# A hybrid decoder layer on eight cores: output projection and routing with the sample tile first, routing cut into pieces, row lists built by one-hot matmuls

## The diff under test

- Constants: the fill of the routing table in DRAM, for which the stage waited, is no longer there; it is issued in `proj`.
- w_out is loaded (with the cast) in the second last slot of the prompt mixers, into the place of w_in, which has then been used.
- `proj`: the sample tile is tile 0. LayerNorm is in another form: VectorE does (t - mean) * g1 in one pass, ScalarE the product with the inverse deviation; GpSimd adds b1. ScalarE copies both halves of the transposed rows; the transposes come two tiles after the product instead of three.
- Routing: three batches (7, 6, 4 tiles), each cut into pieces that stand one per step between the tiles; the first two lie beside later tiles.
- Row lists of full and shared units: per tile and choice a one-hot matrix of ranks (128 x 256) is multiplied with rows that hold partition and tile number in the expert's column, summed over all tiles in PSUM; `moe` needs no table for them. The table is for floating units only, it is written three indirect DMAs a step, and the last batch's are issued in `moe` behind the first gathers.
- Expert 1's weights are loaded at the end of `proj`, since their place holds x and b1 before; `w_flt0` and two of the `ys` buffers take places in the old w_in region.

```diff
--- before.py
+++ after.py
...
-        p.iota(none[:], pattern=[[0, TROW * NE]], base=EMPTY, channel_multiplier=0).then_inc(*mask_made.did("none"))
...
-        s.wait_ge(*mask_made.at("none"))
-        s.dma_start(out=k.tbl.rearrange("(p c) o -> p (c o)", p=128), in_=none[:]).then_inc(*k.tbl_fill.did())
-        s.wait_ge(*k.tbl_fill.at(1))
...
+            if s == NT - 2:
+                p.wait_ge(*pe_a.at("k", NT - 1))
+                p.wait_ge(*pe_w.at("c11", NST - 1))
+                p.dma_start(out=k.w_out_bf, in_=k.w_out.rearrange("(c p) n -> p c n", p=128)).then_inc(*k.wo_in.did())
...
-TILES = [(i, 128 if i < NT else N) for i in range(NT + 1)]
-BATCHES = [(0, 4, 128), (4, 8, 128), (8, 12, 128), (12, 16, 128), (16, 17, N)]
+TILES = [(q, 128 if q else N) for q in range(NT + 1)]
+BATCHES = [(0, 7), (7, 13), (13, NT + 1)]
 NROW = NE * TROW
+LISTS = FIX + 4 * REST
+STEP = [BATCHES[0][1] + 1, BATCHES[1][1] + 1, BATCHES[1][1] + 9]
+
+
+def first_row(q):
+    return (q - 1) * 128 if q else SEQ
+
+
+def mix_tile(q):
+    return q - 1 if q else NT
...
+def scatter(p, k, q, j, last):
+
+    n = TILES[q][1]
+    p.indirect_dma_start(k.tbl, bass.IndirectOffsetOnAxis(ap=k.posi[:n, j, q:q + 1], axis=0), k.tokid[:n, q:q + 1], None,
+                         bounds_check=last, oob_is_err=False).then_inc(*k.tok_out.did())
...
-    w_out_bf = sb("w_out_bf", [128, 8, D], BF16)
-    g1 = sb("g1", [128, D])
-    b1 = sb("b1", [128, D])
+    w_out_bf = k.w_out_bf
+    g1 = k.w_reg[:, 8 * D + 2 * 6144:8 * D + 2 * 6144 + 2 * D].bitcast(F32)
     mixT = [sb(f"mixT{i}", [128, 8, 128], BF16) for i in range(2)]
-    xf = [sb(f"xf{i}", [128, D]) for i in range(2)]
+    xf = [k.wb[1].bitcast(F32)[:, i * D:(i + 1) * D] for i in range(2)]
+    b1 = k.wb[1].bitcast(F32)[:, 2 * D:3 * D]
...
+    rank_bank = k.b[1][:].bitcast(F32)
+    fix_list = k.f[5][:, 0:2 * NE]
+    quad_list = k.f[5][:, 2 * NE:4 * NE]
+
...
+    def pe_x1(t, q):
+        t.wait_ge(*pool_o.at(f"b1{q}"))
+        if q == 0:
+            t.wait_ge(*dve_c.at("x0"))
+        for hf in range(2):
+            if q:
+                t.wait_ge(*act_o.at(f"x{'ab'[hf]}{q - 1}"))
+            for c in range(4):
+                kc = hf * 4 + c
+                ins = t.transpose(out=k.f[2 + hf][:, c * 128:(c + 1) * 128], in_=k.x1[:, q, kc * 128:(kc + 1) * 128],
+                                  identity=k.idf[:])
+            ins.then_inc(*pe_o.did(f"x{'ab'[hf]}{q}"))
...
+    def pe_ranks(t, b):
+        lo, hi = BATCHES[b]
+        t.wait_ge(*dve_x.at("m", b))
+        t.wait_ge(*dve_m.at("add", hi - 1))
+        if b:
+            t.wait_ge(*dve_p.at("s2", b - 1))
+        for q in range(lo, hi):
+            o = rank_bank[:, (q - lo) * 32:(q - lo + 1) * 32]
+            t.matmul(o, lhsT=k.mb_cur[:], rhs=k.m16[:, q, :], start=True, stop=False)
+            ins = t.matmul(o, lhsT=k.ones_bf[:], rhs=k.msum[:, q, :], start=False, stop=True)
+        ins.then_inc(*pe_k.did("rk"))
+
+    def thirds(b):
+
+        lo, hi = BATCHES[b]
+        return [range(i, min(i + 3, hi)) for i in range(lo, hi, 3)]
+
+    def pe_lists(t, b, tiles):
+        lo, hi = BATCHES[b]
+        for q in tiles:
+            n = TILES[q][1]
+            for j in range(2):
+                t.wait_ge(*dve_h.at(f"o{q}{j}"))
+                h = hot[(2 * q + j) % 6]
+                first, final = q == 0 and j == 0, q == NT and j == 1
+                rhs = r_V[:n, j, q - lo].rearrange("p a e -> p (a e)")
+                if first:
+                    t.matmul(k.f[5][:, 0:4 * NE], lhsT=k.ones_bf[:], rhs=k.msum[:, 0, :].unsqueeze(1).to_broadcast([128, 4, NE]),
+                             start=True, stop=False)
+                t.matmul(fix_list, lhsT=h[:n, 0:FIX], rhs=rhs, start=False, stop=False)
+                t.matmul(quad_list, lhsT=h[:n, FIX:LISTS], rhs=rhs, start=False, stop=final).then_inc(*pe_l.did(f"o{q}{j}"))
...
+        pe_mix(t, 0)
+        for s in range(STEP[-1] + 10):
+            if 2 <= s <= NT + 2:
+                pe_x1(t, s - 2)
+            if s + 1 <= NT:
+                pe_mix(t, s + 1)
             if s <= NT:
-                i, n = TILES[s]
-                if i:
-                    t.wait_ge(*act_o.at(f"mt{i - 1}"))
-                for c in range(8):
-                    ins = t.transpose(out=k.b[0][:, c * 128:c * 128 + n], in_=k.mix_all[:n, i, c * 128:(c + 1) * 128],
-                                      identity=k.idb[:n, :n])
-                ins.then_inc(*pe_o.did(f"mt{i}"))
-            if 0 <= s - 3 <= NT:
-                i, n = TILES[s - 3]
-                t.wait_ge(*pool_o.at(f"b1{i}"))
+                pe_y(t, s)
+            for b in range(len(BATCHES)):
+                if s == STEP[b] + 4:
+                    pe_ranks(t, b)
+                for i, tiles in enumerate(thirds(b)):
+                    if s == STEP[b] + 7 + i:
+                        pe_lists(t, b, tiles)
+            if 2 <= s <= NT + 2:
+                pe_logits(t, s - 2)
...
+    def act(a):
+        act_mix(a, 0)
+        for s in range(STEP[-1] + 10):
+            if 2 <= s <= NT + 2:
+                q = s - 2
                 for hf in range(2):
-                    if i:
-                        t.wait_ge(*(dve_o if hf else act_o).at(f"x{'ab'[hf]}{i - 1}"))
-                    for c in range(4):
-                        kc = hf * 4 + c
-                        ins = t.transpose(out=k.f[2 + hf][:, c * 128:c * 128 + n], in_=k.x1[:n, i, kc * 128:(kc + 1) * 128],
-                                          identity=k.idf[:n, :n])
-                    ins.then_inc(*pe_o.did(f"x{'ab'[hf]}{i}"))
+                    a.wait_ge(*pe_o.at(f"x{'ab'[hf]}{q}"))
+                    if q:
+                        a.wait_ge(*pe_o.at(f"lg{q - 1}"))
+                    a.copy(out=x1Tf[:, hf * 4:hf * 4 + 4, :], in_=k.f[2 + hf][:].rearrange("p (k t) -> p k t", k=4)).then_inc(
+                        *act_o.did(f"x{'ab'[hf]}{q}"))
+            if s + 1 <= NT:
+                act_mix(a, s + 1)
+            if 2 <= s <= NT + 2:
+                q, n = TILES[s - 2]
+                if q >= 2:
+                    a.wait_ge(*xh_out[q % 2].at(q // 2))
+                a.copy(out=xh[q % 2][:n, :], in_=k.x1[:n, q, :]).then_inc(*act_o.did(f"bf{q}"))
...
+                a.activation(out=tb[q % 2][:n, :], in_=tb[q % 2][:n, :], func=AF.Copy, scale=m[:n, 1:2]).then_inc(
+                    *act_o.did(f"id{q}"))
+            for b, (lo, hi) in enumerate(BATCHES):
+                m = hi - lo
+                if s == STEP[b]:
                     a.wait_ge(*dve_x.at("t4", b))
-                    a.activation(out=r_t4[:n, 0:m, :], in_=r_t4[:n, 0:m, :], func=AF.Exp).then_inc(*act_x.did("g"))
+                    a.activation(out=r_t4[:, 0:m, :], in_=r_t4[:, 0:m, :], func=AF.Exp).then_inc(*act_x.did("g"))
+                if s == STEP[b] + 2:
                     a.wait_ge(*dve_x.at("dx", b))
-                    a.activation(out=r_s[:n, 8, 0:m], in_=r_s[:n, 8, 0:m], func=AF.Exp).then_inc(*act_x.did("x"))
-
-    def pick(v, n, m, src, width, cand, mx, mn, q, oh, j):
-
-        bc = lambda ap: ap.unsqueeze(2).to_broadcast([n, m, width])
-        io = k.iota8[:n, 0:width].unsqueeze(1).to_broadcast([n, m, width])
+                    a.activation(out=r_s[:, 8, 0:m], in_=r_s[:, 8, 0:m], func=AF.Exp).then_inc(*act_x.did("x"))
...
+    def route_hot(v, b, tiles):
+        lo, hi, m, sc = views(b)
         v.wait_ge(*dve_p.own())
-        v.scalar_tensor_tensor(out=pos[:n, :, lo:hi], in0=k.E_[:n, :, lo:hi], scalar=float(TROW * 128),
-                               in1=k.R_[:n, :, lo:hi], op0=ALU.mult, op1=ALU.add).then_inc(*dve_p.did("p"))
-        v.wait_ge(*dve_p.own())
-        v.tensor_scalar(out=posi[:n, :, lo:hi], in0=pos[:n, :, lo:hi], scalar1=float(PAD - 1), scalar2=None, op0=ALU.add).then_inc(
-            *dve_p.did("pi"))
-
-    pos = sb("pos", [128, 2, NT + 1])
+        v.wait_ge(*dve_x.own())
+        if b == 0:
+            v.wait_ge(*dve_c.at("slot"))
+        for q in tiles:
+            for j in range(2):
+                i = 2 * q + j
+                if q >= 3:
+                    v.wait_ge(*pe_l.at(f"o{q - 3}{j}"))
+                v.tensor_scalar(out=hot[i % 6][:], in0=slot_b[:], scalar1=k.R_[:, j, q:q + 1], scalar2=None,
+                                op0=ALU.is_equal).then_inc(*dve_h.did(f"o{q}{j}"))
+
+    def read_lists(v):
+        v.wait_ge(*pe_l.at(f"o{NT}1"))
+        v.tensor_copy(out=low[:], in_=fix_list[:, 0:NE]).then_inc(*dve_l.did("lo"))
+        for j in range(4):
+            r = slice(j * REST, (j + 1) * REST)
+            ins = v.tensor_copy(out=lowq[r, :], in_=quad_list[r, 0:NE].rearrange("p (q j) -> p q j", j=4)[:, :, j])
+        ins.then_inc(*dve_l.did("lq"))
+        v.wait_ge(*dve_l.own())
+        v.scalar_tensor_tensor(out=k.ufix[:], in0=fix_list[:, NE:2 * NE], scalar=128.0, in1=low[:], op0=ALU.mult,
+                               op1=ALU.add).then_inc(*dve_l.did("fix"))
```

(140 more changed lines are left out.)

431 lines of the change are left out of this document (191 added, 240 removed).

## The program it belongs to

```python
proj = x @ w_in
...
mix = jnp.concatenate([o_attn, o_gdn], axis=-1) @ w_out
x = layer_norm(DEEPNORM_ALPHA * x + mix, ln1_g, ln1_b)
x = layer_norm(DEEPNORM_ALPHA * x + hier_moe(x, w_router_group, w_router_expert, w_gate, w_up, w_down), ln2_g, ln2_b)

def hier_moe(x, w_router_group, w_router_expert, w_gate, w_up, w_down):
    ...
    g_prob = jax.nn.softmax((xt @ w_router_group).astype(jnp.float32), axis=-1)
    g_top_p, g_top = lax.top_k(g_prob, 1)                 # 4 groups
    e_logits = (xt @ w_router_expert)...reshape(n, N_GROUPS, EXPERTS_PER_GROUP)   # 4 x 8
    e_sel = e_logits[jnp.arange(n), g_top[:, 0]]
    e_top_p, e_top = lax.top_k(jax.nn.softmax(e_sel, axis=-1), TOP_K)   # 2 of 8
    e_top_p = e_top_p / jnp.sum(e_top_p, -1, keepdims=True)
    expert_id = g_top * EXPERTS_PER_GROUP + e_top
    gates = g_top_p * e_top_p
    combine = jnp.sum(jax.nn.one_hot(expert_id, N_EXPERTS) * gates[..., None], axis=1)
    h = jax.nn.silu(jnp.einsum('nd,edf->nef', xt, w_gate)) * jnp.einsum('nd,edf->nef', xt, w_up)
    h = h * combine[..., None]
    y = jnp.einsum('nef,efd->nd', h, w_down)
```

## The kernel as it stood

| | before |
|---|---|
| device time, median of 3 | 1755.12 us (1741.96 to 1769.19) |
| profiled execution, its own time | 1759.73 us |
| its span, slowest core | 1758.3 us (cores: 1702.0 to 1758.3) |
| PE / DVE / ACT / POOL busy | 64% / 46% / 45% / 32% |
| chain that ended last | PE 39%, DVE 16%, issue 16%, DMA 13%, ACT 10% |

### Profiler output for the unedited kernel

One profiled execution on the slowest core, in us unless ns is written; L12 is line 12 of the kernel. 1 busy time (PEld: TensorE's weight loads), 2 busy tenths in 40 slices (PEclk: granted clock), 3 DMA queues, 4 the chain that ended last, 5 costly groups with the idle time before them and its releaser, 6 DMA issues.

```text
span 1758.3 us, 33148 instructions; the slowest of 8 cores (1702.0 to 1758.3 us)
## 1 busy us (share of the span) xinstructions
PE 1122.4 (64%) x10522; PEld 712.1 (40%) x10522; DVE 802.2 (46%) x1956; ACT 786.6 (45%) x1665; POOL 554.6 (32%) x574
## 2 busy tenths in 40 slices
PE   0145267878777877877866276662666667775574
PEld 0123135556555655655554244432322333332231
DVE  1213646565656565757553256653312111211177
ACT  1131056656565556656554143330333344443376
POOL 3133232322223232323221123334512222332466
PEclk9955579888888888888887698885778889998898
DMA  8923389965656565654584454330377777665685
GB/s 141 237 30 96 96 98 116 112 82 69 75 67 87 63 79 69 81 69 68 70 65 5 99 166 140 97 84 10 103 249 242 257 262 245 220 254 201 237 274 182
DMA packets 100352, 228.47 MB, mean 130 GB/s; under 512 B 40883, under 2 KB 50132, under 8 KB 94776
## 3 DMA queue, kind: packets, MB, share of 16 engines
q0 software_dynamic: 52000, 90.91, 34.6%
q1 hardware_dynamic: 44440, 94.54, 18.4%
q10 hardware_dynamic: 3744, 40.90, 6.7%
HBM read 285.76 MB, written 108.37 MB: 224 GB/s over the span
## 4 chain that ended last, share of the span: by engine, by line
PE 39%; DVE 16%; issue 16%; DMA 13%; ACT 10%; POOL 2%; another core or an unknown queue 2%; ACTq 1%; DVEq 1%; POOLq 1%; SPq 0%
PE pf L2550 6%; DMA xg<-x1h,ufix 5%; DVE cb L1506 3%; PE pf L2140 3%; PE pb L1051 3%; PE pb L2532 2%; PE pf L1164 2%; PE pf L1178 2%; DMA xg<-x1h,uflt 2%; DMA w_st<-w_in 1%; PE pf L1117 1%; DMA w_out_bf<-w_out 1%; PE pf L1171 1%; PE pf L1259 1%
## 5 line engine op out<-in xcount | busy, mean ns | idle before, releaser
L1506 DVE SCALAR_TENSOR_TENSOR cb<-gT,cw,cb 128x256 f32<-128x256 f32 x288 | 167.3, 584 | 71.5 <-ACT cb L1319 50.0
L2688 DVE TENSOR_TENSOR hh<-pf,sg 128x256 bf16<-128x256 f32 x72 | 30.6, 425 | 292.2 <-ACT sg L2629 227.0
L2140 PE MATMUL pf<-w_out_bf,mixT 128*128 128x512 bf16 (+1 forms) x272 | 74.7, 437 | 73.7 <-ACT mv L2179 28.0
L2607 ACT COPY xTu<-pb 128x1024 bf16<-128x1024 bf16 x72 | 73.0, 1014 | 101.5 <-PE pb L2532 92.8
L1051 PE MATMUL pb<-xT,w_in_bf 128*128 128x256 bf16 x768 | 110.4, 292 | 11.9 <-issue 8.6
L2798 POOL DMA_INDIRECT w_flt<-w_pack,idxw x30 | 30.1, 1004 | 218.8 <-PE pf L2593 191.4
L2532 PE MATMUL pb<-idb,xg 128*128 128x128 bf16 x576 | 53.0, 240 | 56.7 <-DMA xg<-x1h,ufix 45.3
L1051 PEld LDWEIGHTS pb<-xT,w_in_bf 128*128 128x128 bf16 x768 | 73.6, 104 | 35.8 <-issue 22.9
L1164 PE MATMUL pf<-PT 64*64 64x64 f32 x1024 | 48.3, 237 | 46.9 <-ACT PT L1413 43.5
L2140 PEld LDWEIGHTS pf<-w_out_bf,mixT 128*128 128x128 bf16 (+1 forms) x272 | 28.9, 111 | 115.0 <-issue 94.5
L2532 PEld LDWEIGHTS pb<-idb,xg 128*128 128x128 bf16 x576 | 44.1, 151 | 64.9 <-issue 58.9
(11 more groups left out here) (567 smaller groups left out, 3142.5 us busy)
## 6 DMA issues: line engine op xcount, KB each, us to landing
y_buf<-ys SPq DMA_DIRECT2D x72, 512.0 KB
wb_own<-w_pack ACTq DMA_DIRECT2D x14, 1536.0 KB, 17.3
mix_all<-w_pack ACTq DMA_DIRECT2D x12, 1536.0 KB, 19.3
w_pack<-w_gate POOLq DMA_DIRECT2D x32, 512.0 KB, 20.8
w_pack<-w_up POOLq DMA_DIRECT2D x32, 512.0 KB, 23.2
w_pack<-w_down POOLq DMA_DIRECT2D x32, 512.0 KB, 25.6
w_st<-w_in SPq DMA_DIRECT2D x8, 1412.0 KB, 14.0
xf<-x_p SPq DMA_DIRECT2D x16, 512.0 KB, 4.8
```

The costliest lines, as they stand in the source:

```text
L1506: v.scalar_tensor_tensor(out=cb[:, c, :], in0=gT[:, c, j:j + ST], scalar=k.cw[:, j, c:c + 1], in1=cb[:, c, :], op0=ALU.mult, op1=ALU.add). ...
L2140: ins = t.matmul(k.f[half][:n, :], lhsT=mixT[i % 2][:, c, 0:n], rhs=w_out_bf[:, c, half * 512:(half + 1) * 512], start=c == 0, stop=c == 7)
L2607: a.copy(out=xT[u % 2][:], in_=k.b[u % 2][:].rearrange("p (k t) -> p k t", k=8)).then_inc(*act_u.did(f"x{u}"))
```

## On the chip

New time over old: 0.9644, so faster.

The changed kernel takes 1688.26 us (median of 10 runs), the kernel before beside it 1750.7 us: 62 us less, a ratio of 0.9644 (95% interval 0.9593 to 0.9695), which as an interval of the gain is 53 to 71 us. It is faster. Some executions of every kernel fall into a slower state of the chip, and all ratios here compare fast executions with fast ones.

What follows compares the result with a forecast made beforehand. The prediction put the routing stage wholly on the path. Its terms 21 + 37 + 18 + 10 - 6 = 80 us took 1755 to 1675 us; it named 1677 us, range 1650 to 1706.

Steps and rivals of the forecast that it cites:

- The main mechanism: Projection (routing) stage, wholly on the path: the w_out wait and the stalls from routing and table writes go; 21 and 37 us.
- Entry of the projection stage: Before the first w_out product: the 24.70 us load wait moves into the mixers, only x rows (some 4 us) remain; gain 21 us.
- Tiles: First to last w_out product: stalls go, undisturbed period stays 7.2 us; 160 us becomes 123 at 7.7 a tile; gain 37 us.
- Way to the experts: Last w_out product to first gathered rows on TensorE: 67.7 us becomes 49; gain 18 us.
- Start: Constants stage: the 14.95 us wait for the table fill goes; w_in loads still bound what follows; gain 10 us.
- Experts: Expert stage: GpSimd issues eight late table writes ahead of further gathers; about 6 us given back.
- The rival that the experts give everything back: Expert stage: late writes and late expert 1 load cost 1 us per unit, 72 units; about 1748 us; within 2%: 0.04.
- its rival with a stalled mixer end: The give-everything-back case with the end of the mixers also stalled: 1790 us; chance of slower 0.01.

## Looking back

### Why the prediction held, and which of its terms were off

The prediction was 1677 us with a range of 1650 to 1706; 1688 us was measured, 62 us less than before where 80 were forecast. The main cause of the gain is what it named first: stalls of the projection stage. Routing one batch in one block, with its table writes at once, holds TensorE; cut into pieces between the tiles it does not. With only the blocks and the table writes at once put back, the 17 tiles took 153.9 us instead of 128.1 and the ratio to the kernel before rose from 0.9644 to 0.9765 (21 us). Second is the load of w_out, for which TensorE waited 20 to 25 us on the eight cores. With these two, the order of the weight gathers and the table fill put back together, the kernel took as long as before (ratio 1.0001, 0.9965 to 1.0037), so nothing else of the change adds to the sum by itself.

The main mechanism was right. The total was 18 us too large but inside the range: most terms were too large, one was too small, and one stretch had no term.

- **Entry of the projection stage, forecast 21 us.** The load was to move into the mixers' last slots, where only the wait for some rows of x would remain. By the marks of the two kernels the gain is 23.7 us, of which a part is the prompt mixers' own variation; by TensorE's waits it is 19 us (27.2 us for drain and load before, 8.3 after, middle core). With the load alone put back to the start of the stage these waits were 25.8 us. The size was right; that only the x rows would be left was not. TensorE waited for no row of x. The load is issued 18 to 20 us before its first reader and takes 14 to 16 us, and the drain between the stages ends 1.3 to 1.4 us after it has landed, on every core. So 3 to 5 us of the old wait stand in the drain (7.5 to 9.2 us instead of 4.2).
- **Tiles, forecast 37 us at 7.7 us a tile.** The forecast was that an undisturbed tile stays at 7.2 us, as TensorE has work for nearly all of it, and a routing piece adds 0.5. Measured are 31 us at 7.8. From the start of the first product to the start of the last are about 124 us, forecast 123; the term was 6 us too large because the time before, 160 us, was that of the slowest core, where the middle core had about 154. That 7.7 held is luck, two errors that cancel. The undisturbed tile fell to 6.5 us: before, TensorE waited 0.53 us ahead of each product for ScalarE's copy of the transposed rows, and these transposes now stand one tile ahead. And the pieces add 1.3 us a tile on average, not 0.5.
- **Way to the experts, forecast 18 us.** Measured 9 us in the middle core (58.2 to 49.0 from the end of the last product). The term was too large by a factor of two. Part is again the slowest core's number, which is about 4 us above the middle one. The step that failed is the last tile: forecast were 13 us for its product, LayerNorm and logits, measured 28.6 (slowest core). About 4 us of the difference are the clock: TensorE, which no longer has tiles to work on, is granted 0.50 from 1120 to 1165 us, the lower level, where it had 0.91 over the tiles, and the logits take 3.60 us instead of 1.87. About 5 us, an estimate from the same timeline, are order: ScalarE copies the tile ahead only 7 us after it is transposed, behind an exponential of routing that waits for VectorE, and the last tile's transposes stand behind that tile's logits. The rest was not taken apart. The last batch and the lists took less than forecast: 21 us from 1138.4 to 1159.5, with 27 forecast.
- **Start, forecast 10 us.** This step failed. The constants stage does end 11 us earlier (29.4 to 18.6), but the stretch behind it grows by 7.7: a load of w_in for which the conversion waited 11.0 us is then waited for 17.5. With the fill alone put back the prompt mixers started 3 us later and the kernel took 1692.53 us, 0.9664 of before. The forecast said itself that the loads bound what follows, and still counted 10 of 11.
- **Experts, forecast 6 us lost.** The forecast weighed only the late table writes, and missed the one number that decides when GpSimd issues the weights of the floating units. That number alone made the kernel before 10 us faster (1741.29 against 1752.87, ratio 0.9945, 0.9902 to 0.9988). The waits for gathered rows fell from 59 to 16 us and those for floating weights rose from 0 to 34. GpSimd issues both in order; a weight gather whose buffer is not yet free holds the row gathers behind it (in the kernel before GpSimd stood 191 us in all ahead of the weight gathers until a product of an earlier unit had ended). Yet the stage as a whole seems to have gained nothing: 376.9 us before and 377.7 to 379.9 in three kernels that share this stage with the changed one, whose own profiled execution had 364.9. So about as much as the number gains is lost again. The eight late table writes occupy GpSimd for 10 us there (1166.8 to 1177.0), which makes the forecast loss plausible but does not show it. The rival that the experts give everything back, 1 us for each of 72 units, did not come about.
- **Behind the experts, no term.** The way to the final stage and that stage took 118.5 to 119.7 us where they took 113.9. Nothing in the forecast stood for these 5 us, and their cause is open.

Term by term the projection stage and its neighbours gave about 3 (start), 19 (entry), 31 (tiles), 9 (way to the experts), minus 1 to 3 (experts) and minus 5 (behind them), 54 to 56 us beside the 62 measured (53 to 71 by the interval). Against that the forecast had 7 us too much at the start, 2 at the entry, 6 in the tiles, 9 on the way to the experts, 5 behind them, and 3 to 5 too little at the experts. Its own sum gave 1675 us, and it named 1677 without a reason; the 1790 us of its rival with a stalled mixer end came from no sum either. The parts put back one at a time cost 21 to 26 us (routing), 17.5 (w_out), 3 to 6 (fill), and in the kernel before 10 (weight gathers).

What stays open: how much each of the one-hot lists, the sample tile first and the LayerNorm form is worth, and how the gain of the pieces divides between VectorE's blocks and GpSimd's table writes. Only the sum of the first three is known, nothing within 0.4%. That their 14 us in the projection stage are given back in the experts and the final stage rests on single executions. Whether an earlier issue of the w_out load would win the 3 to 5 us in the drain was not run.

### What to carry to other kernels

Price a removed wait by what it was hiding: here 11 us came off in front of a stretch that the loads bound, and 3 arrived. A load that is moved ahead of a drain has to land before the drain, or the wait only changes its place; here 3 to 5 us of it did. Where an engine issues two kinds of transfers in order, look at which of them stands at a wait in front of the other; moving one number was worth about 10 us (2 to 17 by the interval) in the kernel before. Work that an engine does as one block costs less when cut into the idle time between tiles: 26 us of stalls went. But a piece can hold what stands behind it in an engine's order, as the exponential of routing did with the copy for the last tiles.

### What the runs showed of the hardware

Small operations of VectorE stretch when they meet GpSimd's LayerNorm addition. Timeline of the changed kernel, two places, GpSimd and VectorE:

```profile
1048.53 2.34 POOL L2532 TENSOR_TENSOR x<-tb,w_reg 128x1024 f32<-128x1024 f32 x1 [4.01 <-ACT tb L2282]
```

```profile
1047.87 0.19 DVE L2300 TENSOR_TENSOR r_q<-rl,r_s 128x28 f32<-128x28 f32 x1
...
1048.74 2.17 DVE L2307 TENSOR_TENSOR r_oh<-r_q,r_s 128x28 f32<-128x28 f32 x1
```

```profile
1121.47 2.33 POOL L2532 TENSOR_TENSOR x<-tb,w_reg 128x1024 f32<-128x1024 f32 x1 [4.84 <-ACT tb L2282]
```

```profile
1121.57 0.20 DVE L2305 TENSOR_REDUCE r_s<-r_q 128x6 f32<-128x48 f32 x1
1121.87 2.00 DVE L2307 TENSOR_TENSOR r_m<-r_q,r_s 128x48 f32<-128x48 f32 x1
```

An operation of 28 elements takes 0.19 us ahead of GpSimd's addition and 2.17 us beside it, and ends at 1050.91, as the addition does (1050.87). The reduction with one input in SBUF runs beside the addition in 0.20 us; the operation with two inputs in SBUF waits for its end (1123.87 against 1123.80). The Trainium skill, "SBUF — State Buffer", section "Who interferes with whom", states that a VectorE instruction with two SBUF inputs contends with a GpSimd instruction that reads SBUF, and one with at most one such input, outside the 2-port modes, does not; this trace agrees, with these numbers. It costs up to 2 us in a step with a routing piece. That it explains the gap between 6.5 and 7.8 us a tile was not tested.

A drain of all engines with a GpSimd-issued load under way lasted until that load had landed; the drain that ended last was GpSimd's or SyncE's. In four kernels with the w_out load ahead of the drain, on eight cores each, the load took 14.0 to 18.4 us and the first TensorE instruction behind the drain started 1.3 to 1.6 us after its landing; TensorE waited 7.1 to 11.9 us there. With no such load under way it waited 4.2 to 4.5 us (kernel before), and with only that load moved behind the drain 4.2 to 5.4 again. That the drain waits for the transfer is read off this constant distance; no run had the load issued earlier.
